# Query and gate projections between the x tiles, and the first chunks loaded in pieces, in a decoder layer on 8 cores

## The chip, the cores and the metric

The kernel runs on the 8 cores of one Trainium2 chip: cores 0 to 3 on one die, 4 to 7 on the other. Each core runs the same program on its own 64 of the 512 rows of the sequence, and nothing is exchanged between cores. The metric is the device time in microseconds (us) of the slowest core. The arithmetic is float32; where a product is made of a rounded high part and a remainder, three matmuls in the float32r form take the place of one.

## The reference

One decoder layer on x (512 rows, 2048 columns):

```
hn = rmsnorm(x) * gain
q, k, v, x_lru, g_lru = split(hn @ w_in)            # 5 x 1024 columns
y_attn = stick_breaking_attention(q, k, v)          # 8 heads of 128, strictly causal
xc = causal depthwise conv of x_lru over 4 rows
r = sigmoid(xc @ w_r + b_r); i = sigmoid(xc @ w_i + b_i)     # block diagonal, 8 blocks of 128
a = exp(8 * r * log_sigmoid(lambda));  h_t = a_t h_{t-1} + sqrt(1 - a_t^2) * i_t * xc_t
y_lru = h * gelu(g_lru)
m = concat(rmsnorm(y_attn), rmsnorm(y_lru)) @ w_out
x = x + rmsnorm(m)
x = x + rmsnorm((silu(hn2 @ w_gate) * (hn2 @ w_up)) @ w_down)    # d_ff 5632
```

## The kernel before

All weights come from HBM in chunks of 1 MB (128 partitions of 8 KB). SyncE (SP) issues them one after the other in the order of a list, `plan` (L69 to L100). Each `use(kind, numbers, start, each)` appends chunks and gives each a due time, the estimated time of its use. A loop at L292 gives every chunk the slot whose last holder has the earliest due time. There are 21 slots: 9 of `ring` from the start, and `late`, `spare` and `wide`, which other data holds at first. A slot that was held has a condition (`before[key]`), and SP waits for it in the order of the list (L331), so a chunk whose slot isn't free holds up all behind it. After the chunk ("gu", 7) SP also waits until all 16 `u_made` are counted (L338) before it loads the residual rows and goes on.

The layer runs in stages, and what each engine does is written out in order.

Stage X makes the recurrent branch. There are 8 x tiles, one per head, of 16 column blocks with three matmuls each (`x_tile`, L358). They read the transposed input xT in two parts, `act_hi` and `act_lo`, and the head's weights wx in two parts, `wx_hi` and `wx_lo`. ScalarE makes the high parts by a copy and VectorE the rest. Both parts of wx have two buffers, so `wx_part(n)` waits until tile n-2 is done (`x_done`). The first two tiles are woven by quarters (q, n): (0,0), (0,1), (1,0), (1,1), (2,0), (3,0), (2,1), (3,1). Then come tile 2, the sums of squares, tile 3, and gates(0); then tiles 4 to 7, each with the `gates` of an earlier head behind it. `conv(n)` on VectorE takes tile n from its bank and makes `xc`; `gates(n)` are two matmuls on it; `gate_values`, `decay` and `mult_root` on ScalarE and `recur` on VectorE make the head's recurrence.

Stage Q/G follows at L541: `own_rows` multiplies this core's 64 rows by w_q (8 chunks) and then by w_g (8 chunks), with gates(5), gates(6) and gates(7) among them. VectorE scales q into `q_sb` (L952), TensorE turns it (L548), and ScalarE copies it to `qT` (L729); g goes the same way through `g_scaled` (L971) and a Gelu on ScalarE (L739).

Stage Z is the scores. `queries_wide(0)` and `queries_wide(1)` multiply `qT` by w_k into 4 banks each; ScalarE copies units 0, 2, 4, 6 out (`wide_part`, L718) and VectorE units 1, 3, 5, 7 (`wide_rest`, L959). Then g is turned (L561), VectorE makes `yl` of it (L973 to L979), and for each of 16 blocks `turn_wide`, a split into `wq_hi` and `wq_lo`, and `scores` follow. Unit 4 takes the bank of the gates, so it waits for the last `ri_ready` (L432). After the scores come the stick-breaking weights, stage U (`weighted` and `attended`), the output projection and the feed-forward network (FFN) in 11 groups of 8 chunks "gu" and 4 chunks "down".

The small loads (the column gains, `prm`, `valid_sb`, and `gates_sb` of 1 MB) are issued by ScalarE between its first copies (L682 to L686).

## Time and profile before

| | |
|---|---|
| time, median of 3 runs | 686.99 us (686.82 to 687.04) |
| the profiled execution: time, span of the slowest core (core 4) | 684.01 us, 682.3 us |
| spans of the 8 cores | 677.6 to 682.3 us |
| TensorE matmuls busy | 558.8 us (82%) |
| VectorE, ScalarE busy | 163.2 us, 165.2 us (24% each) |
| DMA | 209.11 MB, mean 306 GB/s |
| chain that ended last: PE, DMA | 48%, 42% |

The page cuts the span into 40 slices of 17.1 us; a digit is the busy share in tenths (9 is 90% or more):

```profile
PE   0999999998999799979999988786756666666664
DVE  2885676654332711020000000000000000000001
ACT  3762885883225633301000000000000000000001
PEclk9999999999999899887888888888999999999998
DMA  8995312999999999799999999999999999999993
```

In the trace each float32 matmul of `own_rows`, `queries_wide`, the gates and the FFN stands as two records, and each float32r matmul of the x tiles and scores as one. A record's end is modelled: consecutive starts tell the pace, not the length of one record. All times below are from the start of the span of core 4.

### The profile page before, as it was taken

The numbers are of one execution on the slowest core, as the hardware profiler recorded it, in microseconds if no ns is written. First come the engines' busy times: TensorE is split into PE (matmuls) and PEld (weight loads), VectorE is DVE, ScalarE is ACT, GpSimd is POOL, SyncE is SP. The second block draws the span as 40 slices with busy tenths as digits, with TensorE's granted clock in tenths as the row PEclk, the third lists the DMA queues.
The fourth block names the chain that finished last, engine by engine and source line by source line (L and its number), as shares of the span: only waits on it lengthen the run. The fifth ranks groups of instructions, "written<-read, shape, count | busy, mean of one in ns | idle before, by whom it ended". The sixth has DMA issues, their size and how long they took to land.

```text
span 682.3 us, 6087 instructions; the slowest of 8 cores (677.6 to 682.3 us)
## 1 busy us (share of the span) xinstructions
PE 558.8 (82%) x2602; PEld 269.5 (40%) x2602; DVE 163.2 (24%) x240; ACT 165.2 (24%) x207; POOL 4.6 (1%) x21
## 2 busy tenths in 40 slices
PE   0999999998999799979999988786756666666664
PEld 0877776335685588623333322121111111111111
DVE  2885676654332711020000000000000000000001
ACT  3762885883225633301000000000000000000001
POOL 2000000000000000000000000000000000000000
PEclk9999999999999899887888888888999999999998
DMA  8995312999999999799999999999999999999993
GB/s 251 333 329 201 122 62 73 303 349 347 339 346 321 322 341 338 225 347 343 346 348 344 323 344 348 344 350 322 347 339 349 349 328 341 343 350 348 326 340 136
DMA packets 30313, 209.11 MB, mean 306 GB/s; under 512 B 4560, under 2 KB 4560, under 8 KB 4944
## 3 DMA queue, kind: packets, MB, share of 16 engines
q1 hardware_dynamic: 28816, 207.63, 89.2%
q10 hardware_dynamic: 1472, 1.11, 0.6%
q8 instruction: 20, 0.33, 0.2%
q14 instruction: 5, 0.04, 0.0%
HBM read 208.20 MB, written 0.52 MB: 306 GB/s over the span
## 4 chain that ended last, share of the span: by engine, by line
PE 48%; DMA 42%; ACT 4%; DVE 4%; issue 1%; SPq 1%; DVEq 0%; ACTq 0%
DMA late<-w_down 15%; PE z_ps L606 11%; DMA late<-w_in_ffn 10%; DMA ring<-w_in_ffn 10%; PE bank L518 6%; DMA ring<-w_down 4%; PE z_ps L354 4%; PE z_ps L356 4%; PE z_ps L355 4%; DMA ring<-xT 3%; PE bank L354 3%; PE bank L414 3%; PE bank L356 3%; PE bank L355 3%; PE bank L507 2%; PE bank L401 2%
## 5 line engine op out<-in xcount | busy, mean ns | idle before, releaser
L606 PE MATMUL z_ps<-ring,own 128*64 128x512 f32 x288 | 75.5, 657 | 22.0 <-DMA ring<-w_in_ffn 22.0
L606 PE MATMUL z_ps<-late,own 128*64 128x512 f32 x272 | 70.8, 656 | 21.1 <-DMA late<-w_in_ffn 21.1
L354 PE MATMUL z_ps<-act_hi,wx_hi 128*128 128x512 f32 x96 | 39.6, 413 | 17.2 <-DVE act_lo L851 15.6
L518 PE MATMUL bank<-late,h_sb 128*64 128x512 f32 x144 | 37.7, 647 | 14.2 <-DMA late<-w_down 13.2
L606 PEld LDWEIGHTS z_ps<-ring,own 128*64 128x64 f32 x288 | 20.0, 146 | 73.3 <-DMA ring<-w_in_ffn 36.7
L518 PE MATMUL bank<-ring,h_sb 128*64 128x512 f32 x144 | 37.4, 647 | 13.2 <-DMA ring<-w_down 13.2
L606 PEld LDWEIGHTS z_ps<-late,own 128*64 128x64 f32 x272 | 19.4, 147 | 71.2 <-issue 38.2
L821 ACT ACTIVATE silu_sb<-z_ps 128x256 f32<-128x256 f32 x6 | 2.3, 383 | 185.3 <-PE z_ps L421 185.3
L821 ACT ACTIVATE silu_sb<-bank 128x256 f32<-128x256 f32 x5 | 1.9, 383 | 164.5 <-PE bank L421 164.5
L356 PE MATMUL z_ps<-act_hi,wx_lo 128*128 128x512 f32 x96 | 38.2, 398 | 0.0
L355 PE MATMUL z_ps<-act_lo,wx_hi 128*128 128x512 f32 x96 | 38.1, 397 | 0.0
L1099 DVE TENSOR_SCALAR gu_sb<-z_ps,stat 128x512 f32<-128x512 f32 x11 | 8.3, 751 | 116.2 <-PE z_ps L606 116.2
L1102 DVE TENSOR_TENSOR h_sb<-z_ps,silu_sb 128x256 f32<-128x256 f32 x6 | 2.5, 425 | 113.2 <-ACT silu_sb L821 113.2
L1102 DVE TENSOR_TENSOR h_sb<-bank,silu_sb 128x256 f32<-128x256 f32 x5 | 2.1, 425 | 113.2 <-ACT silu_sb L821 113.2
L354 PEld LDWEIGHTS z_ps<-act_hi,wx_hi 128*128 128x128 f32 x96 | 18.5, 193 | 22.7 <-issue 16.1
L606 PE MATMUL z_ps<-wide,own 128*64 128x512 f32 x80 | 22.6, 693 | 4.9 <-DMA wide<-w_in_ffn 4.6
L518 PEld LDWEIGHTS bank<-late,h_sb 128*64 128x64 f32 x144 | 9.8, 144 | 41.3 <-issue 20.6
L354 PE MATMUL bank<-soft_hi,act_hi 128*128 128x512 f32 (+1 forms) x64 | 23.2, 363 | 3.4 <-DVE soft_lo L1030 3.4
L518 PEld LDWEIGHTS bank<-ring,h_sb 128*64 128x64 f32 x144 | 10.1, 145 | 39.7 <-issue 21.5
L414 PE MATMUL bank<-ring,own 128*64 128x512 f32 x112 | 25.1, 596 | 0.0
L518 PE MATMUL bank<-ring,yT 128*64 128x512 f32 x96 | 22.9, 633 | 0.0
L354 PE MATMUL z_ps<-wq_hi,act_hi 128*128 128x512 f32 (+1 forms) x64 | 21.9, 343 | 1.0 <-DVE wq_lo L841 1.0
(210 smaller groups left out, 776.4 us busy)
## 6 DMA issues: line engine op xcount, KB each, us to landing
ring<-w_in_ffn SPq DMA_DIRECT2D x36, 1024.0 KB, 32.9
late<-w_in_ffn SPq DMA_DIRECT2D x34, 1024.0 KB, 32.4
ring<-w_down SPq DMA_DIRECT2D x18, 1024.0 KB, 33.2
late<-w_down SPq DMA_DIRECT2D x18, 1024.0 KB, 32.6
ring<-w_out_rows SPq DMA_DIRECT2D x12, 1024.0 KB, 19.8
wide<-w_in_ffn SPq DMA_DIRECT2D x10, 1024.0 KB, 31.5
ring<-w_x SPq DMA_DIRECT2D x8, 1024.0 KB, 24.8
ring<-w_q SPq DMA_DIRECT2D x8, 1024.0 KB, 11.6
```

Of the source, the lines that this page charges most:

```text
L354: pe.matmul(ps, lh, rh, start=start, stop=False, skip_group_check=shared)
L355: pe.matmul(ps, lh, rl, start=False, stop=False, skip_group_check=shared)
L356: return pe.matmul(ps, ll, rh, start=False, stop=stop, skip_group_check=shared)
L401: mm = pe.matmul(bank[4 + g], gates_sb[:, n, g, :], xc[:, n % 2, :], start=True, stop=True)
L414: mm = pe.matmul(ps[hp * OWN:(hp + 1) * OWN, :], own[:, kt, :], w[:, at:at + NC], start=kt == 0, stop=kt == KT - 1)
L507: mm = pe.matmul(bank[7][hp * OWN:(hp + 1) * OWN, hh * P:(hh + 1) * P], uT[:, kt % 3, row:row + OWN], chunk("v", n)[:, at:at + P], start=k ...
L518: mm = pe.matmul(banks[c // 2][hp * OWN:(hp + 1) * OWN, :], lhs, chunk(kind, n)[:, c * NC:(c + 1) * NC], start=first, stop=last)
L606: mm = pe.matmul(ps[hp * OWN:(hp + 1) * OWN, :], own[:, kt, :], chunk("gu", 8 * i + n)[:, at:at + NC], start=kt == 0, stop=kt == KT - 1)
L821: nc.scalar.activation(silu_sb[:, :, :], gate, ACT.Silu).then_inc(silu_ready, 1)
L1099: nc.vector.tensor_scalar(gu_sb[:, :], bank[i % 2], rstd_ffn, None, ALU.mult).then_inc(gu_out, 1)
L1102: nc.vector.tensor_tensor(h_sb[:, i % 2, :, :], up, silu_sb[:, :, :], ALU.mult).then_inc(h_ready, 1)
```

## The change

The order of the work in the stages X and Q/G is written anew, and so is the list of chunks:

```diff
-    use("wx", range(2, 8), 24, 12)
-    use("q", range(8), 113, 2.4)
-    use("g", range(8), 136, 1.9)
-    use("k", range(4), 155, 2)
-    Z_START, U_START = 163, 236
+    use("wx", [2], 35, 1)
+    use("wx", [3], 47, 1)
+    use("q", range(3), 51, 1.8)
+    use("wx", [4], 66, 1)
+    use("q", range(3, 6), 71, 1.8)
+    use("wx", [5], 82, 1)
+    use("q", [6, 7], 90, 1.8)
+    use("wx", [6], 94, 1)
+    use("g", [0], 94, 1.8)
+    use("wx", [7], 110, 1)
+    use("g", range(1, 4), 111, 1.8)
+    use("g", range(4, 8), 129, 1.8)
+    use("k", range(4), 148, 2)
+    Z_START, U_START = 157, 229
...
         for n in range(2):
             first_free[RING + 8 + n] = (x_done, HEADS)
-            free_at.append(104)
+            free_at.append(144)
```

SP issues the chunks wx 0 and xT 0 in four pieces each (512 columns, 256 KB), every piece with a semaphore of its own, and the small loads behind xT 3:

```diff
+            first_piece(w0, w0_from, 0, wx0_loaded)
+            for n in range(4):
+                first_piece(x0, x0_from, n, xT0_loaded)
+            for n in range(1, 4):
+                first_piece(w0, w0_from, n, wx0_loaded)
             for key in plan:
+                if key in in_pieces:
+                    continue
...
+                if key == ("xT", 3):
+                    sp.dma_start(prm[:, :, 0:PARAMS], lru_params).then_inc(small_loaded, 16)
+                    sp.dma_start(valid_sb[:, :], valid).then_inc(small_loaded, 16)
+                    sp.dma_start(gates_sb[:, :, :, :], gate_w).then_inc(gates_loaded, 16)
```

TensorE (`q` now goes to bank 6 and `g` to bank 7; the sums of squares go to bank 5):

```diff
             later_tile(2)
             input_sums()
+            pe.wait_ge(own_made, 1)
+            own_rows("q", bank[6], range(3))
             later_tile(3, row_scales)
             gates(0)
-            for n in range(4, 8):
-                later_tile(n)
-                gates(n - 3)
-            pe.wait_ge(own_made, 1)
-            pe.wait_ge(in_mean, 1)
-            own_rows("q", bank[6], range(4))
+            own_rows("q", bank[6], range(3, 6))
+            gates(1)
+            later_tile(4)
+            gates(2)
+            own_rows("q", bank[6], [6, 7])
+            own_rows("g", bank[7], [0])
+            gates(3)
+            later_tile(5)
+            gates(4)
+            own_rows("g", bank[7], range(1, 4))
+            pe.wait_ge(q_scaled, 1)
+            turn(bank[6], q_sb, HH, q_turned)
+            later_tile(6)
             gates(5)
-            own_rows("q", bank[6], range(4, 8))
+            own_rows("g", bank[7], range(4, 8))
             gates(6)
-            pe.wait_ge(q_scaled, 1)
-            turn(bank[7], q_sb, HH, q_turned)
-            own_rows("g", bank[6], range(4))
-            gates(7)
-            own_rows("g", bank[6], range(4, 8))
+            later_tile(7)
 
             pe.wait_ge(x_out, HEADS - 1)
             pe.wait_ge(qT_ready, 1)
+            pe.wait_ge(g_scaled, 1)
             queries_wide(0)
+            gates(7)
             pe.wait_ge(x_out, HEADS)
-            pe.wait_ge(g_scaled, 1)
             queries_wide(1)
```

ScalarE copies the pieces of wx 0 and xT 0 as they land. Its order behind coef_ready becomes (`head_values(n)` is gate_values, the three decays and mult_root of head n):

```diff
+            wx_part(4)
+            head_values(0)
+            wx_part(5)
+            head_values(1)
+            wx_part(6)
+            head_values(2)
+            head_values(3)
+            wx_part(7)
+            head_values(4)
+            act.wait_ge(q_turned, 1)
+            nc.scalar.activation(qT, bank[6].rearrange("p (a n) -> p a n", a=HH), ACT.Copy).then_inc(qT_ready, 1)
+            head_values(5)
+            head_values(6)
...
             wide_part(0)
+            head_values(7)
             act.wait_ge(g_scaled, 1)
             nc.scalar.activation(g_sb[:, :], g_sb[:, :], ACT.Gelu_apprx_tanh).then_inc(gelu_ready, 1)
             wide_part(1)
```

VectorE takes the same pieces, and its order becomes (`head(n)` is conv(n + 1), then recur(n)):

```diff
+            wx_rest(4)
+            head(0)
+            wx_rest(5)
+            head(1)
+            wx_rest(6)
+            head(2)
+            until_used(dve, "q", 7)
+            nc.vector.tensor_scalar(q_sb[:, :], bank[6], rstd_own, SCALE, ALU.mult, ALU.mult)\
+                .then_inc(q_scaled, 1)
+            head(3)
+            wx_rest(7)
+            head(4)
+            head(5)
+            until_used(dve, "g", 7)
+            dve.wait_ge(q_turned, 1)
+            nc.vector.tensor_scalar(g_sb[:, :], bank[7], rstd_own, None, ALU.mult).then_inc(g_scaled, 1)
+            recur(6)
+            conv(7)
...
-            recur(HEADS - 2)
+            wide_rest(0)
             recur(HEADS - 1)
-            wide_rest(0)
-            until_used(dve, "g", 7)
-            nc.vector.tensor_scalar(g_sb[:, :], bank[6], rstd_own, None, ALU.mult).then_inc(g_scaled, 1)
             wide_rest(1)
             dve.wait_ge(g_turned, 1)
```

## Rows read from the trace of the kernel before

**Rows 1.** Windows: busy PE, PEld, DVE, ACT, POOL; PE clock, DMA share, GB/s

```profile
102.00:119.00 17.00, 17.00 (x70) 12.02 (x70) 12.27 (x17) 9.24 (x12) 0.00 (x0) 1.00 0.22 69
500.00:600.00 100.00, 64.28 (x270) 17.01 (x266) 3.10 (x5) 0.77 (x2) 0.00 (x0) 1.00 1.00 342
...
280.00:285.00 5.00, 3.68 (x46) 3.21 (x44) 0.71 (x2) 2.72 (x5) 0.00 (x0) 1.00 0.34 96
```

**Rows 2.** Timeline of SP's issues: start, us, what, count

```profile
281.04 0.33 SPq L339 DMA_DIRECT2D resid<-x_own  x1
```

**Rows 3.** Chain of waits, its pieces in the first 42 us

```profile
27.64 2.57 ACT act_hi L642 x4
...
41.58 0.50 PE z_ps L354
```

**Rows 4.** Timeline of TensorE, first matmuls

```profile
18.32 0.63 PE L354 MATMUL z_ps<-act_hi,wx_hi 128*128 128x512 f32 x1
18.74 0.63 PE L355 MATMUL z_ps<-act_lo,wx_hi 128*128 128x512 f32 x1
...
20.63 0.49 PE L354 MATMUL z_ps<-act_hi,wx_hi 128*128 128x512 f32 x1
...
39.59 0.39 PE L356 MATMUL z_ps<-act_hi,wx_lo 128*128 128x512 f32 x1
```

**Rows 5.** Timeline of ScalarE, first 35 us

```profile
8.95 1.91 ACT L642 ACTIVATE wx_hi<-ring 128x2048 fp32r<-128x2048 f32 x1 [6.41 <-DMA ring<-w_x]
16.35 1.89 ACT L642 ACTIVATE wx_hi<-ring 128x2048 fp32r<-128x2048 f32 x1
```

**Rows 6.** Timeline of TensorE, stages Q/G and Z

```profile
117.93 7.09 PE L414 MATMUL bank<-ring,own 128*64 128x512 f32 x32
124.95 1.98 PE L401 MATMUL bank<-xc,gates_sb 128*128 128x512 f32 x4
...
136.60 0.66 PE L421 MATMUL bank<-ident,q_sb 128*128 128x128 f32 x4 [0.73 <-DVE q_sb L952]
...
153.03 2.75 PE L438 MATMUL z_ps<-ring,yT 128*64 128x512 f32 x12
...
158.14 3.65 PE L438 MATMUL bank<-ring,yT 128*64 128x512 f32 x16 [1.50 <-issue]
...
162.67 1.06 PE L453 MATMUL bank<-ident,wide 128*128 128x128 f32 x8 [0.29 <-DVE wide L965]
164.71 0.50 PE L354 MATMUL z_ps<-wq_hi,act_hi 128*128 128x512 f32 x1 [0.98 <-DVE wq_lo L841]
```

**Rows 7.** Timeline of VectorE, conv of tile 6, head 7, start of stage Z

```profile
101.59 2.28 DVE L841 TENSOR_TENSOR wx_lo<-ring,wx_hi 128x2048 fp32r<-128x2048 f32 x1
...
105.09 2.32 DVE L867 SCALAR_TENSOR_TENSOR xc<-xs,prm,xc 128x512 f32<-128x512 f32 x3
...
154.92 0.22 DVE L895 COPY h_own<-t_t 128x64 f32<-128x64 f32 x1
...
161.83 0.69 DVE L965 COPY wide<-bank 128x512 f32<-128x512 f32 x1 [1.03 <-PE bank L438]
...
163.96 1.29 DVE L841 TENSOR_TENSOR wq_lo<-bank,wq_hi 128x512 fp32r<-128x512 f32 x2
```

**Rows 8.** Timeline of ScalarE, head 7

```profile
146.22 0.69 ACT L668 ACTIVATE r_t<-bank,prm 128x512 f32<-128x512 f32 x1 [1.84 <-PE bank L401]
...
150.91 1.28 ACT L680 ACT_TABLE_LOAD   x1
152.20 0.63 ACT L680 ACTIVATE v_t<-v_t 128x512 f32<-128x512 f32 x1
```

**Rows 9.** Windows around an idle TensorE, columns as in rows 1

```profile
228.00:230.00 2.00, 0.00 (x0) 0.00 (x0) 1.31 (x4) 1.94 (x4) 0.00 (x0) 1.00 0.73 209
...
232.00:234.00 2.00, 2.00 (x8) 1.63 (x9) 0.88 (x2) 2.00 (x3) 0.00 (x0) 0.50 1.10 340
234.00:236.00 2.00, 2.00 (x10) 1.82 (x10) 1.40 (x1) 1.26 (x2) 0.00 (x0) 0.75 0.99 299
```

More of the change, by code:

```diff
@@ L197, in decoder_layer @@
         wx_split = sem("wx_split")
+        wx0_high = sem("wx0_high")
+        wx0_split = sem("wx0_split")
+        wx0_loaded = [sem(f"wx0_loaded{n}") for n in range(4)]
+        xT0_loaded = [sem(f"xT0_loaded{n}") for n in range(4)]
         xT_high = sem("xT_high")
@@ L682, in _ @@
             act.dma_start(gains[:, :], col_gains).then_inc(gains_loaded, 16)
-            wx_part(0)
-            act.dma_start(prm[:, :, 0:PARAMS], lru_params).then_inc(small_loaded, 16)
-            act.dma_start(valid_sb[:, :], valid).then_inc(small_loaded, 16)
-            act.dma_start(gates_sb[:, :, :, :], gate_w).then_inc(gates_loaded, 16)
+            wx0_part(0)
             act.wait_ge(gains_loaded, 16)
             xT_part(0)
+            for q in range(1, 4):
+                wx0_part(q)
             wx_part(1)
@@ L843, in wx_rest, with wx0_rest @@
             def wx_rest(n):
-                dve.wait_ge(wx_high, n + 1)
+                dve.wait_ge(wx_high, n)
                 rest(wx_lo[:, n % 2, :], chunk("wx", n), wx_hi[:, n % 2, :], wx_split)
+            def wx0_rest(q):
+                dve.wait_ge(wx0_high, q + 1)
+                cols = slice(q * NC, (q + 1) * NC)
+                rest(wx_lo[:, 0, cols], chunk("wx", 0)[:, cols], wx_hi[:, 0, cols], wx0_split)
             def xT_rest(q):
@@ L895, in recur_on @@
                 nc.vector.tensor_copy(h_own[:, n, :], t_t[:, u, CORES - 1::CORES]).then_inc(lru_done, 1)
-            wx_rest(0)
+            wx0_rest(0)
             dve.wait_ge(gains_loaded, 16)
             xT_rest(0)
+            for q in range(1, 4):
+                wx0_rest(q)
             wx_rest(1)
@@ L945, in _, with head @@
             conv(0)
-            for n in range(HEADS):
-                if n + 4 < HEADS:
-                    wx_rest(n + 4)
-                if n == HEADS - 2:
-                    until_used(dve, "q", 7)
-                    nc.vector.tensor_scalar(q_sb[:, :], bank[6], rstd_own, SCALE, ALU.mult, ALU.mult)\
-                        .then_inc(q_scaled, 1)
+            def head(n):
                 if n + 1 < HEADS:
                     conv(n + 1)
-                if n < HEADS - 2:
-                    recur(n)
+                recur(n)
+            wx_rest(4)
[16 more added lines that the diff above has]
+            conv(7)
             def wide_rest(dc):
```

57 lines of the change are left out of this document (30 added, 27 removed).

## The prediction

> **What bounds the kernel now.** I read the slices first. TensorE and the DMA are each near full for long stretches, but not the same ones. The windows make it sharper: from 500 to 600 us the DMA is full (share 1.00, 342 GB/s) while TensorE is busy 64 of 100 us; from 102 to 119 us it is the other way round, TensorE full and the DMA at 0.22 [rows 1]. So the FFN is bound by its weights, and the first 280 us by the compute chain. The join of the two decides what a saved microsecond is worth. From 280 to 285 us the DMA share is only 0.34 [rows 1]: all that could be fetched has been. At 281.04 us SP issues the residual rows, which wait for the sixteenth `u_made` [rows 2], and every chunk from ("gu", 8) on stands behind them in SP's order. That leaves 80 gu and 44 down chunks, 124 x 1.049 MB = 130 MB, at 342 GB/s 380 us, or 661 us before the tail of 20 us. The end therefore moves one for one with the moment at which TensorE makes the sixteenth `u_made`. From the first matmul of the scores at 164.71 us [rows 6] on, the stages up to there are untouched, and the list of waits names no DMA that TensorE waited for in them. So I compare one event: the first matmul of the scores.
>
> It splits in three: tile 2 starts at 41.58 us [rows 3]; the wide queries start at 153.03 us, 111.45 later; the scores start at 164.71 us, 11.68 after that [rows 6].
>
> **The change: the start.** TensorE starts its second group, (0,1), at 20.63 us [rows 4], when wx 1 is split; that took 4.28 us from 16.35 us, the start of the high copy [rows 5]. The pieces let group (0,0) start long before that, at about 8 us, since wx 0 was whole at 8.95 us [rows 5]. But (0,1) still needs wx 1, which stands behind the same 2 MB. Its landing isn't shown; it lies between 8.95 us plus two chunks at 342 GB/s (3.07 us each), 15.1 us, and 16.35 us. Group (0,1) then starts at 19.4 to 20.6 us, and TensorE, done with (0,0) at about 13 us, idles some 6 us. The seven groups from there take 19.2 us (20.63 to 39.59 and one matmul) [rows 4], so the stream ends at 38.6 to 39.8 us.
>
> What that idle stretch costs is a clock. The first matmuls follow each other at 0.42 us (18.32, 18.74) [rows 4], that is 1.2 GHz, the later ones at 0.23 us, 2.4 GHz. Around 228 us TensorE was idle for 2 us and little busy on either side, and the granted clock was then 0.50 for 2 us and 0.75 for 2 us [rows 9]: 2 x 0.50 + 2 x 0.25 = 1.5 us lost. I expect the same behind the 6 us gap, 1.5 to 2 us (ten matmuls by 0.2). The Trainium skill says the same in "TensorE: Matmul & The Clock Gate" (the HAM clock gate): idleness throttles the array to half rate and only activity lifts it; by that rule an early start followed by a hole buys nothing. So tile 2 starts at 40.1 to 41.8 us; I take 40.9, a gain of 0.7. If the clock holds, it starts at 38.6 at best, a gain of 3.0.
>
> The small loads on SP's queue stand ahead of wx 2. Before, none of them stood in that queue; gates_sb alone is 1 MB, 3.07 us. xT 3 landed by 27.64 us [rows 3], or up to 3 us earlier now that the small loads don't run beside it; wx 2 then lands at about 31 to 34 us, and its copy waits for tile 0 anyway. I price it at 0, between -1 (less traffic beside xT) and +3 (the many small packets of `prm` block the queue). The split copies of wx 0 cost ScalarE and VectorE four starts instead of one, beside waiting for wx 1: 0.
>
> **The middle.** Tile 2 to the start of the wide queries holds the same TensorE work in another order, without gates(7), which moves behind (1.92 to 1.98 us) [rows 6]; and the 0.73 us in which the turn of q waited for its scaling [rows 6] goes, because q_scaled now comes a tile earlier. 111.45 - 1.92 - 0.73 = 108.8 us. One wait is new. gates(3) needs conv(3), which on VectorE stands behind the rest of wx 6, and wx 6 may be copied only when tile 4 is done. From that moment: the copy 1.89 us [rows 5], then from the rest of wx to the end of conv 101.59 to 107.41, 5.82 us [rows 7], and 0.3 for three hand-offs: 8.0 us. TensorE meanwhile has gates(2) and three chunks of own rows, 1.95 + 3/4 x 7.02 (117.93 to 124.95) [rows 6] = 7.2 us. So it waits 0.8 us; 0 to 1.2. Before, every conv had a whole tile beside it. The other gates have their tile or 5 us of own rows beside them and wait for nothing. q, g and k chunks: SP now frees slots tens of us ahead of their use, 0. Middle: 109.6 us.
>
> **The tail.** This is where the change pays. Before, TensorE still had 7 us of g rows behind gates(7), and these hid head 7's recurrence: it ended at 155.14 us, when the wide queries had hardly begun [rows 7]. Now the x tile of head 7 is the last big piece of TensorE, and behind it VectorE and ScalarE must do, one after the other:
>
> conv(7), 3.8 us (the 5.82 above less 2.2 for the rest of wx [rows 7], and 0.15 until it starts); gates(7), 1.98 us [rows 6]; from the first sigmoid at 146.22 us [rows 8] to the end of the recurrence at 155.14 us [rows 7], 8.92 us (three table loads of ScalarE in the whole chain are inside it or beside it); `wide_rest(1)`, two copies of 0.69 us [rows 7], now behind recur(7) on VectorE; yl, 162.52 to 163.96 us, 1.44 us [rows 7]; wq_lo and the hand-off to the scores, 0.75 us (163.96 to 164.71) [rows 6, 7]; 0.1 for hand-offs. Sum: 18.3 us from the end of tile 7 to the scores, against 11.7 before. ScalarE's branch is as long: the square root ends at +6.6 us behind the sigmoid's start (152.83 - 146.22) [rows 8], then a table load of 1.28 us, the Gelu and two wide copies, about 1.9 us, 9.8 against VectorE's 10.3. Of the 18.3 us TensorE works some 11 (wide queries, gates(7), turns) and idles the rest, most of it in one stretch behind `queries_wide(1)`.
>
> The Trainium skill ("ScalarE: Activation LUTs", What ACT_TABLE_LOAD costs) prices a switch of tables at about 2.66 us with its drain. In this trace the load takes 1.28 us and the square root starts 0.01 us behind it (150.91, 152.20) [rows 8], so the sum goes by 1.28; by the page's figure the branch through sigmoid, exp, root and Gelu would be an estimated 4 us longer.
>
> **Behind the tail.** The idle stretch of 3.5 us behind the wide queries, with a turn and another 1.2 us idle after it, is like the one at 228 us. I expect the same 1.5 us of lost clock [rows 9] in the first scores, where TensorE has no slack; 0 to 2.
>
> **The sum.** Scores start after tile 2: 109.6 + 18.3 = 127.9 us, before 123.1: +4.8. Start -0.7, clock in the scores +1.5: +5.6 us. The profiled execution took 684.01 us (span 682.3), so it would take 689.6; the median of the runs is 3.0 us above it, 686.99, and I put the same 5.6 on it: 692.6 us, 0.8% slower.
>
> **Rivals.**
> 1. The array keeps its full clock in both gaps. For: the waits of 0.73 and 1.50 us in stages Q/G and Z [rows 6] cost no clock, the matmuls behind them kept their pace. Against: rows 9, and both gaps are longer. Then +4.8 - 2.2 = +2.6: 689.6 us.
> 2. The tail is hidden, and the kernel is faster. If the recurrence of head 7 did not stand ahead of `wide_rest(1)` and of the Gelu in effect, only TensorE's own work would count behind tile 7: wide queries, gates and turn, 162.67 - 153.03 = 9.64, less its waits of 1.50 and 0.29 [rows 6], and 1.95 for gates(7): 9.8 us. Tile 7 ends at 40.9 + 109.6 = 150.5, so the wide turn would start at 160.3 instead of 162.67: -2.3, 684.7 us. It decides from the point where the chain above is under 9.8 us; it is 16.1 to the wide turn by the rows. Rows against it are many; for it only that I may have misread an order.
> 3. The DMA's idle time at 102 to 119 us (share 0.22) [rows 1] is filled and comes off the end, some 30 us or more: 655 us. Against: the empty queue at 281 us [rows 1, 2]; what is fetched earlier only waits for that moment.
> 4. The small loads block the queue and wx 2 comes up to 3 us late: 695.6 us.
> 5. The start gains its 3.0 us, the clock holds and the wait at gates(3) stays away: +1.0, no measurable difference, 688 us.
>
> **Chances and range.** Forecast 0.55, rival 1 0.22, rival 2 0.11, rival 3 0.02, rival 4 0.05, rival 5 0.05. A difference of 0.2% (1.4 us) is about what can be told from none: faster 0.13, same 0.06, slower 0.81. The range takes in rival 1, the unknown start and rival 4: 688.6 to 695.5 us. Below it lie rivals 2, 3 and 5, with 0.18.
>
> **What would show it.** The first matmul before 10 us, then a hole until about 20; tile 2 at 40 to 41.5; a wait of under 1 us ahead of gates(3); the end of tile 7 at 150 to 151; 18 us from there to the scores at 169 to 171; a granted clock of 0.5 behind 166 us; and SP's issue of the residual rows at about 286 or 287 us. I am wrong if the scores start before 165 us, or if they start later and that issue doesn't.

## The result, and the profile after

The changed kernel takes 715.89 us (median; 713.6 to 717.29 in 8 runs), the kernel before, run beside it, 687.15 us (686.82 to 688.71 in 8 runs): ratio 1.0413, 95% interval 1.0396 to 1.043. It is slower, as forecast, but by 28.7 us where 5.6 were forecast, and outside the range. On nearly every chip some executions of either kernel have one or more pairs of cores, (0,1), (2,3) and so on, at over 705 us; where that is the exception, the ratios below leave such executions out. The profiled execution took 715.38 us with a span of 713.6.

The page of the changed kernel, slowest core (6): the span, then busy tenths in 40 slices of 17.8 us, TensorE's granted clock, and the DMA.

```profile
span 713.6 us, 6104 instructions; the slowest of 8 cores (709.6 to 713.6 us)
...
PE   2699999999699979997999766666666666666664
...
PEclk9688888888799989998899999999999999999998
DMA  7999366444934999979999999999999999999994
```

The PEclk row is the news. In the x tiles, slices 3 to 10, it reads 8, a granted clock of 0.81; the kernel before had 1.00 at 102 to 119 us [rows 1]. The same columns (busy PE, PEld, DVE, ACT, POOL; clock, DMA share, GB/s) for the changed kernel, core 6:

```profile
18.00:22.00 4.00, 0.00 (x0) 0.00 (x0) 0.06 (x1) 1.91 (x1) 0.00 (x0) 0.50 0.98 326
...
30.00:32.00 2.00, 2.00 (x11) 1.65 (x10) 2.00 (x4) 2.00 (x3) 0.00 (x0) 1.00 1.05 336
32.00:34.00 2.00, 2.00 (x9) 1.69 (x8) 1.97 (x2) 2.00 (x2) 0.00 (x0) 0.81 1.02 324
...
140.00:160.00 20.00, 20.00 (x73) 11.42 (x73) 6.43 (x12) 7.69 (x9) 0.00 (x0) 0.81 0.53 184
...
280.00:285.00 5.00, 5.00 (x44) 4.26 (x40) 1.00 (x1) 0.72 (x2) 0.00 (x0) 1.00 1.01 346
310.00:315.00 5.00, 5.00 (x54) 4.43 (x54) 0.00 (x0) 1.37 (x2) 0.00 (x0) 1.00 0.07 28
500.00:600.00 100.00, 64.08 (x272) 17.21 (x268) 2.77 (x5) 1.15 (x3) 0.00 (x0) 1.00 1.00 340
```

TensorE idles at 18 to 22 us, restarts at half clock at 24.29, is at full clock again at 30 us, and from 32 us on stays at a granted 0.81 to the end of the x tiles. All eight cores show the fall, between 28 and 32 us. Core 6 has the latest restart: on the other seven it comes at 18.9 to 21.5 us, behind a hole of some 6 us and not of 9. From 500 to 600 us nothing has changed against rows 1. The empty queue that stood at 280 us [rows 1] now stands at 310 us: the join of the two halves has moved.

TensorE's timeline of the same core (start, duration; in brackets the idle time before, and what ended it):

```profile
10.70 0.76 PE L386 MATMUL z_ps<-act_hi,wx_hi 128*128 128x512 f32 x1 [10.70 <-DVE act_lo L906]
...
24.29 0.80 PE L386 MATMUL z_ps<-act_hi,wx_hi 128*128 128x512 f32 x1 [9.21 <-DVE wx_lo L891]
24.88 0.63 PE L387 MATMUL z_ps<-act_lo,wx_hi 128*128 128x512 f32 x1
...
46.93 0.43 PE L386 MATMUL z_ps<-act_hi,wx_hi 128*128 128x512 f32 x1
...
175.58 3.38 PE L470 MATMUL z_ps<-ring,yT 128*64 128x512 f32 x12
...
195.11 0.79 PE L386 MATMUL z_ps<-wq_hi,act_hi 128*128 128x512 f32 x1 [0.56 <-DVE wq_lo L891]
```

Group (0,1) starts at 24.29 us (20.63 before [rows 4]; as means over the eight cores 20.8 and 19.9), tile 2 at 46.93 with matmuls 0.26 us apart (41.58 [rows 3], 0.23 apart), the wide queries at 175.58 (153.03 [rows 6]), the scores at 195.11 (164.71 [rows 6]). And SP's issues:

```profile
6.02 0.71 SPq L363 DMA_DIRECT2D ring<-w_x  x1
...
12.06 11.99 SPq L366 DMA_DIRECT2D valid_sb<-valid  x1
...
314.10 0.33 SPq L371 DMA_DIRECT2D resid<-x_own  x1
```

The residual rows are issued at 314.10 us, 281.04 before [rows 2]: 33.1 us later, and the span is 31.3 us longer. From that issue to the end it is 399.5 us now and was 401.3. The reading of the bound holds; what went wrong lies ahead of it.

### The profile page after: what moved, and what is told of

The parts are those of the page before. It is cut to its first block, busy times and chain, and to the rows that moved or that the text cites. A ratio compares the mean times of both kernels' runs of the same rounds, so it can differ in the third digit from the quotient of the medians.

```text
span 713.6 us, 6104 instructions; the slowest of 8 cores (709.6 to 713.6 us)
## 1 busy us (share of the span) xinstructions
PE 564.2 (79%) x2602; PEld 280.8 (39%) x2602; DVE 163.6 (23%) x243; ACT 165.7 (23%) x210; POOL 4.6 (1%) x21
## 4 chain that ended last, share of the span: by engine, by line
PE 47%; DMA 44%; ACT 4%; DVE 3%; SPq 1%; issue 1%; DVEq 0%; ACTq 0%
DMA ring<-w_in_ffn 9%; DMA late<-w_in_ffn 9%; DMA late<-w_down 9%; DMA wide<-w_in_ffn 9%; PE z_ps L646 7%; PE z_ps L386 5%; PE z_ps L388 5%; PE z_ps L387 5%; PE bank L446 5%; DMA ring<-w_down 5%; PE bank L550 4%; PE bank L386 3%; PE bank L388 3%; PE bank L387 3%; PE bank L433 2%; PE bank L539 2%
## 5 line engine op out<-in xcount | busy, mean ns | idle before, releaser
L646 PE MATMUL z_ps<-ring,own 128*64 128x512 f32 x288 | 70.4, 614 | 34.7 <-DMA ring<-w_in_ffn 34.6
L646 PE MATMUL z_ps<-late,own 128*64 128x512 f32 x272 | 64.2, 602 | 23.1 <-DMA late<-w_in_ffn 23.1
L386 PE MATMUL z_ps<-act_hi,wx_hi 128*128 128x512 f32 x96 | 43.6, 455 | 19.9 <-DVE act_lo L906 10.7
L550 PE MATMUL bank<-late,h_sb 128*64 128x512 f32 x144 | 34.8, 603 | 16.0 <-DMA late<-w_down 15.0
L550 PE MATMUL bank<-ring,h_sb 128*64 128x512 f32 x144 | 34.2, 601 | 15.3 <-DMA ring<-w_down 15.3
L388 PE MATMUL z_ps<-act_hi,wx_lo 128*128 128x512 f32 x96 | 42.0, 438 | 0.0
L387 PE MATMUL z_ps<-act_lo,wx_hi 128*128 128x512 f32 x96 | 42.0, 437 | 0.0
L446 PE MATMUL bank<-ring,own 128*64 128x512 f32 x128 | 34.8, 703 | 0.0
L386 PEld LDWEIGHTS z_ps<-act_hi,wx_hi 128*128 128x128 f32 x96 | 21.3, 222 | 25.1 <-issue 11.3
L891 DVE TENSOR_TENSOR wx_lo<-ring,wx_hi 128x2048 fp32r<-128x2048 f32 (+1 forms) x11 | 18.8, 1708 | 28.4 <-ACT wx_hi L682 28.4
L550 PEld LDWEIGHTS bank<-ring,h_sb 128*64 128x64 f32 x144 | 9.4, 136 | 39.8 <-issue 20.0
```

Source lines behind the costliest of these rows:

```text
L386: pe.matmul(ps, lh, rh, start=start, stop=False, skip_group_check=shared)
L387: pe.matmul(ps, lh, rl, start=False, stop=False, skip_group_check=shared)
L388: return pe.matmul(ps, ll, rh, start=False, stop=stop, skip_group_check=shared)
L446: mm = pe.matmul(ps[hp * OWN:(hp + 1) * OWN, :], own[:, kt, :], w[:, at:at + NC], start=kt == 0, stop=kt == KT - 1)
L550: mm = pe.matmul(banks[c // 2][hp * OWN:(hp + 1) * OWN, :], lhs, chunk(kind, n)[:, c * NC:(c + 1) * NC], start=first, stop=last)
L646: mm = pe.matmul(ps[hp * OWN:(hp + 1) * OWN, :], own[:, kt, :], chunk("gu", 8 * i + n)[:, at:at + NC], start=kt == 0, stop=kt == KT - 1)
```

## The experiments

They ran in five batches, each on one chip beside the kernel before. Beside each ratio I count the pairs of cores over 705 us, as with the changed kernel they are the rule on two chips. "The fall" is the fall of the granted clock to 0.81 in the x tiles.

**First batch: the order, the start, and the hole, each alone.**

`order_only`: the new order of chunks and its new list, with the old start (first chunks whole, small loads on ScalarE's queue).

```
-        in_pieces = (("wx", 0), ("xT", 0))
+        in_pieces = ()
...
-                if key == ("xT", 3):
-                    sp.dma_start(prm[:, :, 0:PARAMS], lru_params).then_inc(small_loaded, 16)
...
+            act.dma_start(prm[:, :, 0:PARAMS], lru_params).then_inc(small_loaded, 16)
```

> The new order of the x tiles, q and g and its list of chunks, with the start as it was: wx 0 and xT 0 whole, small loads issued by ScalarE. Theory A (the start lowers the clock, the order does not): the granted clock stays 1.00 from 20 to 160 us; tile 2 starts at 41.6 us as before; the scores start 4.8 us later than before (middle 109.6, tail 18.3), or up to 6.3 with lost clock behind the idle tail; ratio 1.007 to 1.010, 692 to 694 us. Theory B (own rows between x tiles are what lowers the clock): 0.81 in the x tiles, over 705 us.

Ratio 1.0119 (1.0086 to 1.0152), with the x tiles at clock 1.00. Core 3, TensorE:

```profile
98.26 1.98 PE L413 MATMUL bank<-xc,gates_sb 128*128 128x512 f32 x4 [0.91 <-DVE xc L898]
...
158.44 3.65 PE L450 MATMUL bank<-ring,yT 128*64 128x512 f32 x16 [1.45 <-ACT i_t L692]
165.63 1.12 PE L433 MATMUL bank<-ident,q_sb 128*128 128x128 f32 x4 [3.54 <-ACT q_sb L766]
167.28 1.94 PE L465 MATMUL bank<-ident,wide 128*128 128x128 f32 x8 [0.54 <-DVE wide L1008]
```

and the windows behind it:

```profile
165.00:170.00 5.00, 3.27 (x13) 2.50 (x14) 4.19 (x8) 2.74 (x5) 0.00 (x0) 0.52 1.00 306
170.00:175.00 5.00, 5.00 (x18) 4.61 (x19) 0.58 (x1) 0.44 (x1) 0.00 (x0) 0.50 0.75 293
```

The tail of the prediction stands here piece by piece: the wait of 0.91 us at gates(3), one of 3.54 us for the Gelu behind head 7's chain, and half clock behind it. The order alone costs about 8 us, somewhat more than the forecast of the whole change, and it does not bring the 0.81.

`start_only`: the old order with the new start.

```
-            own_rows("q", bank[6], range(3))
             later_tile(3, row_scales)
             gates(0)
+            for n in range(4, 8):
+                later_tile(n)
+                gates(n - 3)
...
+            own_rows("q", bank[6], range(4))
```

> The order and list of before, with the new start: the pieces, and the small loads behind xT 3 on SP. Theory A (the start lowers the clock): granted clock 0.81 from about 30 us through the x tiles, tile 2 at 45 to 46 us instead of 41.6, ratio 1.03 to 1.04 (some 20 us for the clock over 120 us of matmuls and 4 us for the late tile 2). Theory B (the order does it): clock 1.00, and at most the 4 us of the late start, ratio 1.006 or less.

Ratio 1.0014 (0.999 to 1.0038), where theory A expected 1.03 to 1.04. On all eight cores the clock is at half for 7 to 10 us around the restart, until 24.6 to 29.6 us, and 1.00 behind it (on core 3 half once more for 3.4 us, behind a wait of 3 us). Of its pairs 4 of 40 are over 705 us, of the kernel before 11 of 100 on this chip.

`held_start`: the changed kernel, its first matmul held until wx 1 is split, so without an early group and a hole.

```
+            pe.wait_ge(wx_split, 1)
             for q, n in ((0, 0), (0, 1), (1, 0), ...
```

> The changed kernel, but TensorE's first matmul waits until wx 1 is split, so that there is no early group and no hole; TensorE starts once at about 24 us and goes on. Theory A1 (the early group followed by an idle stretch and a second start is what brings the 0.81): clock 1.00 in the x tiles, ratio 1.012 to 1.020 (7 us of tail and order, 4 to 7 us of late start), 696 to 700 us. Theory A2 (the pieces or the small loads on SP do it in another way, by the DMA or by bringing the cores into step): 0.81 stays and the ratio is 1.04 or more.

Ratio 1.0148 (1.0123 to 1.0173), x tiles at 1.00, 2 of 40 pairs over 705 us. All of the change but the early start costs some 10 us on this chip, not 29; the changed kernel itself was not run on it.

`early_burst`: the kernel before, with matmuls of no use (the unit matrix by itself) at the start, ahead of its first group.

```
+            for _ in range(16):
+                pe.matmul(bank[7][:, 0:P], ident[:, :], ident[:, :], start=True, stop=True)
```

> The kernel before, with 16 extra matmuls of the unit matrix (128 x 128) on TensorE in the first 8 us, into a bank that is not in use; nothing else is changed, so TensorE works for some 4 us, idles some 8 us and starts the x tiles as before. Theory A1 (burst, hole, second start): granted clock 0.81 in the x tiles and 20 us more, ratio about 1.03. If what matters is that the early matmuls are real, dense ones or the DMA pattern: no change, ratio 1.000.

694.02 to 722.47 us in 4 runs, three of them with a pair over 705, so no ratio. The profiled one had half clock in the first x tiles, on core 0 until 21.6 us, and 1.00 behind it, and 0.81 only from 161 us on, in cores 0, 1, 6 and 7: not the picture of the changed kernel. It settles nothing.

**Second batch: is it the chip, and which part.**

`changed_again`: the changed kernel unaltered, on another chip.

> The changed kernel itself, unaltered, beside the kernel before on this chip. Theory C (the 0.81 in the x tiles belongs to the change): it is there again, SP issues the residual rows about 314 us, ratio 1.04. Theory D (the change costs 10 to 11 us in the order and the start, the 0.81 comes and goes with the chip and the execution): where the clock is 1.00 in the x tiles, the residual rows go out at about 292 us (281.0 + 8.2 of the order alone + 2.8 of the start alone), and the ratio is 1.013 to 1.017.

Ratio 1.0433 (1.0381 to 1.0486), from two of its six executions. But in the profiled execution cores 0 and 1 kept 1.00 in the x tiles, with the residual rows at 293.53 and 289.04 us and spans of 693.6 and 689.5, while cores 2 to 7 fell to 0.81 at about 31 us, with 307.6 to 311.2 us and spans of 709 to 716. Windows of core 0, then of core 2:

```profile
60.00:100.00 40.00, 40.00 (x166) 24.14 (x164) 25.71 (x35) 22.37 (x24) 0.00 (x0) 1.00 0.75 252
```

```profile
60.00:100.00 40.00, 40.00 (x143) 25.45 (x139) 22.58 (x32) 16.38 (x19) 0.00 (x0) 0.81 0.68 228
```

One execution shows both prices: some 10 us without the fall, some 30 with it, and it comes by pairs of cores.

`pieces_only`: old order, small loads on ScalarE's queue, only the first two chunks in pieces.

```
+            first_piece(w0, w0_from, 0, wx0_loaded)
+            for n in range(4):
+                first_piece(x0, x0_from, n, xT0_loaded)
+            for n in range(1, 4):
+                first_piece(w0, w0_from, n, wx0_loaded)
```

> The kernel before with only the chunks wx 0 and xT 0 in pieces; the small loads stay on ScalarE's queue. If the pieces are what makes the start late: the first 10 us move 1.4 to 1.6 MB instead of 2.0 to 2.4, group (0,1) starts at 21.5 to 24 us instead of 20.6, and behind the hole its matmuls run at half clock. If the small loads on SP do it: group (0,1) at 20.6 us or earlier.

Cores 0 and 1 at 0.81 in the x tiles (residual rows at 308.2 and 305.9 us), the others at 1.00 (281.5 to 286.9). So the fall needs neither the new order nor SP's small loads. wx 1 was split at 23.1 us in the mean of the cores (before 19.8): the pieces do make the start late. 5 of 12 pairs were over 705 us, of the kernel before 2 of 28; with no execution free of such a pair there is no ratio.

`small_on_sp`: the kernel before, only the small loads moved to SP behind xT 3.

```
+                if key == ("xT", 3):
+                    sp.dma_start(prm[:, :, 0:PARAMS], lru_params).then_inc(small_loaded, 16)
+                    sp.dma_start(valid_sb[:, :], valid).then_inc(small_loaded, 16)
+                    sp.dma_start(gates_sb[:, :, :, :], gate_w).then_inc(gates_loaded, 16)
```

> The kernel before with whole chunks, and only the small loads moved to SP behind xT 3. If they are harmless as priced: wx 1 lands by 16.4 us, group (0,1) at 20.6 us or up to 1 us earlier, xT 3 1 to 3 us earlier than 27.6 us, tile 2 at 39.8 to 41 us. If their small packets block the queue ahead of wx 2: tile 2 later than 42 us.

The run without a pair over 705 took 686.19 us (before 688.2 to 691.9 in such runs); no hole, 1.00 in the x tiles, residual rows at 277.9 to 283.7 us.

`order_mended`: `order_only` with TensorE's cover (other work for it while head 7's chain runs) put back behind tile 7, conv(3) ahead of the rest of wx 6 on VectorE, g's scaling behind conv(7) there, and TensorE's wait for that scaling moved to where g is needed.

```
             later_tile(7)
+            own_rows("g", bank[7], [5, 6])
+            gates(7)
+            own_rows("g", bank[7], [7])
```

> The order-only kernel with two edits: g chunks 5 to 7 go behind tile 7 (gates(7) between 6 and 7), and conv(3) goes ahead of the rest of wx 6 on VectorE. If the loss of the order is TensorE's idle time in the tail and ahead of gates(3): 5.3 + 0.8 us less than order_only and no half clock behind it, so residual rows at 281 to 282 us and ratio 0.997 to 1.002. If it is something else (the interleaving itself, the new list of chunks): 288 us or more, ratio over 1.008.

Ratio 1.0136 (1.0094 to 1.0178), where 0.997 to 1.002 was expected. Tile 7 ended 6.5 us earlier than in `order_only` (mean of the cores), and nothing came of it. Timeline of core 6: TensorE, then VectorE, then ScalarE.

```profile
149.78 3.65 PE L413 MATMUL bank<-xc,gates_sb 128*128 128x512 f32 x4 [2.01 <-DVE xc L901]
...
168.43 1.11 PE L433 MATMUL bank<-ident,q_sb 128*128 128x128 f32 x4 [3.54 <-ACT q_sb L769]
...
145.95 0.22 DVE L929 COPY h_own<-t_t 128x64 f32<-128x64 f32 x1
146.09 0.68 DVE L895 TENSOR_TENSOR xs<-bank,row_scale 128x512 f32<-128x512 f32 x1
...
157.91 0.60 ACT L665 ACTIVATE wide<-z_ps 128x512 f32<-128x512 f32 x1 [1.12 <-PE z_ps L452]
...
159.82 0.69 ACT L695 ACTIVATE r_t<-bank,prm 128x512 f32<-128x512 f32 x1
```

conv(7) starts at 146.09 us, right behind the end of recur(6), though tile 7 was there at 144.12. Head 7's first sigmoid starts at 159.82 us, behind the two copies of `wide_part(0)`, which wait for wide queries that TensorE starts only behind gates(7) and the last g chunk. I had mended TensorE's order, and for head 7 the order that the change wrote for ScalarE and VectorE still held the tail.

**Third batch: the tail mended, the pieces timed.**

`head7_first`: `order_mended` with conv(7) ahead of recur(6) on VectorE and head 7's values ahead of `wide_part(0)` on ScalarE.

```
-            recur(6)
-            conv(7)
+            head(6)
...
-            wide_part(0)
             head_values(7)
+            wide_part(0)
```

> The mended new order with head 7's work moved up: VectorE does conv(7) ahead of recur(6), ScalarE does head_values(7) ahead of wide_part(0). Start as in the kernel before. Theory (the tail is head 7's chain over VectorE and ScalarE, and what stands ahead of each of its links there; in the mended order conv(7) ended 2 us late behind recur(6), and head_values(7) stood behind two copies of wide_part(0)): conv(7) starts within 0.5 us of tile 7's end, gates(7) does not wait over 0.5 us, the compare scores start about 162 to 166, SP's residual issue at 281 to 285, ratio to the kernel before 0.997 to 1.004. Rival (ScalarE has no room: whatever comes first there, the copies of wide_part(0) or head 7's values, delays the other, and TensorE waits for it): ratio 1.008 to 1.014 as the mended order gave.

Ratio 1.002 (1.0003 to 1.0038), residual rows at 279.4 to 286.1 us. Core 5, VectorE, ScalarE, TensorE:

```profile
144.22 0.69 DVE L895 TENSOR_TENSOR xs<-bank,row_scale 128x512 f32<-128x512 f32 x1 [6.00 <-PE bank L368]
...
150.44 0.69 ACT L695 ACTIVATE r_t<-bank,prm 128x512 f32<-128x512 f32 x1
...
163.22 0.50 PE L366 MATMUL z_ps<-wq_hi,act_hi 128*128 128x512 f32 x1 [0.98 <-DVE wq_lo L871]
```

Against `order_mended` two engines' lists changed and TensorE's not at all: the sigmoid comes some 9 us earlier, the scores start at 162.8 to 167.1 us on the eight cores instead of 170.3 to 174.2, in the mean 8.2 us earlier, and 8 us are back. With that the tail is shown, and the other q and g places of the new order cost almost nothing. They bring nothing either. Whether the two lines would do it without TensorE's cover was not run.

`pieces_timed`: `pieces_only` again, in more runs.

> The old order with the first chunks in pieces, the small loads on ScalarE's queue; the first matmul group starts as soon as its first piece is split, then TensorE has a hole until wx 1 is split. Theory (the start with an early group, a hole and a restart is what brings the granted 0.81 in the x tiles): several pairs of cores show x tiles at 0.81 from about 30 us and a residual issue at 300 to 310; ratio 1.01 to 1.04. Rival (it takes the denser new order besides, and one profile of the pieces alone was chance): all cores at 1.00 in the x tiles, ratio 0.998 to 1.005.

Ratio 1.0038 (1.0021 to 1.0055), 3 of 40 pairs over 705 us: here the fall was rare. In the profiled execution one pair had it. Windows of core 0, then of core 4:

```profile
18.00:22.00 4.00, 0.00 (x0) 0.00 (x0) 0.38 (x2) 1.91 (x1) 0.00 (x0) 0.52 0.95 313
...
30.00:34.00 4.00, 4.00 (x19) 3.34 (x18) 3.88 (x6) 4.00 (x6) 0.00 (x0) 1.00 0.94 320
...
60.00:100.00 40.00, 40.00 (x147) 31.28 (x147) 23.43 (x37) 21.24 (x22) 0.00 (x0) 0.81 0.23 86
```

```profile
18.00:22.00 4.00, 0.00 (x0) 0.00 (x0) 0.93 (x1) 1.91 (x1) 0.00 (x0) 0.50 0.98 335
...
30.00:34.00 4.00, 4.00 (x19) 3.30 (x18) 3.97 (x5) 4.00 (x3) 0.00 (x0) 1.00 0.98 334
...
60.00:100.00 40.00, 40.00 (x165) 30.65 (x164) 28.26 (x38) 23.76 (x27) 0.00 (x0) 1.00 0.28 101
```

Same program, same hole (9.3 and 8.8 us on cores 0 and 4), same restart, same moment; one pair falls and the other does not. The hole is no sufficient cause.

`pieces_held`: the same with the first matmul held for wx 1, as in `held_start`.

> pieces_timed with one wait more: TensorE's first matmul waits until wx 1 is split, so the loads come in the same pieces at the same times but there is no early group and no hole. Theory (early group and hole bring the 0.81): clock 1.00 in the x tiles on all cores, tile 2 some 2 us later than in pieces_timed at full clock, residual issue 284 to 288, ratio 1.003 to 1.010, below pieces_timed. Rival (the loads in pieces, or the slower first transfers, bring it): the same share of core pairs at 0.81 as in pieces_timed, ratio 1.01 to 1.04.

Ratio 1.0112 (1.0079 to 1.0144); all cores at 1.00 in the profiled execution, but 2 of 20 pairs over 705 us. Too few of either to tell the theories apart, and holding costs 5 us more than the hole.

`small_sp_timed`: `small_on_sp` again, in more runs.

> The kernel before with one edit: the three small loads (parameters, valid, gate weights) are issued by SP behind the plan's xT 3, no longer by ScalarE behind its first copy; first chunks whole, old order. Theory (ScalarE's copies of xT 0 and wx 1 come earlier by the issues that it is rid of, and nothing of SP's waits for it): ratio 0.996 to 1.000. Rival (the issue of the small loads holds SP while its ring has free slots, and the later chunks come late): ratio 1.002 to 1.006, with tile 2 or 3 later than before.

Ratio 0.9994 (0.9978 to 1.001). SP, core 7:

```profile
5.61 13.24 SPq L341 DMA_DIRECT2D valid_sb<-valid  x1
...
19.54 8.36 SPq L338 DMA_DIRECT2D ring<-w_x  x5
```

The small load of `valid` does hold SP, for 13.24 us, and wx 2 is issued at 19.54 us instead of behind 4.8. It costs nothing, as wx 2 can't be copied before tile 0 is done.

**Fourth batch: control and three ways around it, on one chip.**

`changed_control`: the changed kernel unaltered.

> The changed kernel unaltered, as the control of the three runs beside it on this chip: they differ from it in one thing each. Both theories expect what two chips gave: most pairs of cores with x tiles at a granted 0.81, ratio about 1.04. Should it come out at 1.01 to 1.02 here, the fall of the clock depends on the chip, and the three beside it are read against that.

Ratio 1.012 (1.0086 to 1.0154), and in the profiled execution the x tiles at 1.00 on all cores; 3 of 44 pairs over 705 us, of the kernel before 9 of 76. This is the changed kernel without the fall, and so the run by which the prediction's steps can be read. A window of core 2 (columns as above), then its TensorE:

```profile
60.00:100.00 40.00, 39.09 (x158) 23.44 (x157) 29.52 (x40) 25.19 (x27) 0.00 (x0) 1.00 0.83 266
```

```profile
20.14 0.79 PE L386 MATMUL z_ps<-act_hi,wx_hi 128*128 128x512 f32 x1 [5.01 <-DVE wx_lo L891]
...
98.67 1.98 PE L433 MATMUL bank<-xc,gates_sb 128*128 128x512 f32 x4 [0.91 <-DVE xc L922]
...
151.62 2.80 PE L470 MATMUL z_ps<-ring,yT 128*64 128x512 f32 x12
...
166.05 1.11 PE L453 MATMUL bank<-ident,q_sb 128*128 128x128 f32 x4 [3.54 <-ACT q_sb L789]
...
170.20 0.79 PE L386 MATMUL z_ps<-wq_hi,act_hi 128*128 128x512 f32 x1 [0.56 <-DVE wq_lo L891]
```

`hole_filled`: the changed kernel with matmuls of no use behind group (0,0).

```
+                if (q, n) == (0, 0):
+                    for _ in range(36):
+                        pe.matmul(bank[7], wx_hi[:, 0, 0:P], act_hi[:, 0, :], start=True, stop=True)
```

> The changed kernel with 36 matmuls of no use (into a bank that is free then) behind the first group, so that TensorE works on through most of the hole between about 15 and 24 us instead of idling; everything else, the new order and the pieces too, is the same. Theory (the idle stretch and the restart at half clock bring the 0.81): clock 1.00 from 14 to 26 us and in the x tiles, spans per pair 690 to 702, ratio 1.010 to 1.018. Rival 1 (the early start, more columns in the first 40 us, brings it, hole or not): x tiles at 0.81 as in the control, ratio 1.035 to 1.045. Rival 2 (loads in pieces or SP's small loads): as rival 1.

Ratio 1.0104 (1.0015 to 1.0194). The fill takes away the half clock at the restart: on core 2 the matmuls of (0,1) follow each other at 0.23 us from their first on. The very first matmuls, of (0,0), still follow at 0.43 us, half clock. (The granted-clock column reads 1.00 there, as it does ahead of the first change that a core's record holds; the pace tells.) The x tiles are at 1.00 on all cores; cores 0 and 1 fell to 0.81 only at 164 us. As the control kept its clock too, this decides nothing on the 0.81. Of the change's 8 us the fill gives back at most a little.

`held_again`: as `held_start`.

> The changed kernel with TensorE's first matmul held until wx 1 is split, as in the held start before, now beside the control on one chip. Theory (early group and hole bring the 0.81): ratio 1.012 to 1.018, no more pairs at 0.81 than the kernel before shows. Rival (the new order with loads in pieces and small loads on SP brings it): pairs at 0.81 as in the control, ratio 1.035 to 1.045.

Ratio 1.0148 (1.0062 to 1.0235), as on the first chip tried; 1 of 16 pairs over 705 us.

`start_again`: as `start_only`.

> The old order with the new start (pieces, early group, hole, small loads on SP), now beside the control. Theory (the start alone brings the 0.81): a share of pairs at 0.81 like the control's, ratio 1.02 to 1.04 where it falls. Rival (start and new order are both needed: in the old order TensorE stands still for 0.73 us before turn q and the x tiles stall more at their start, and the clock recovers or holds): no more pairs at 0.81 than the kernel before, ratio 1.000 to 1.004 as on the first chip tried.

Ratio 1.0012 (0.9982 to 1.0041), 3 of 40 pairs over 705 us. On the same chip the changed kernel gave 1.012: the order is where those 8 us are.

**Fifth batch: one more chip.**

`changed_last` and `last_filled`: the changed kernel, and `hole_filled`, unaltered.

> The changed kernel unaltered once more, on whatever chip this is, as the control of last_filled. Two chips gave 1.041 and 1.043 with most pairs of cores at 0.81 in the x tiles, one gave 1.012 with 41 of 44 pairs at full clock. Both theories expect one of these two numbers here; 1.04 would let the run beside it decide.

> The changed kernel with 36 matmuls of no use behind the first group, which fill the hole. If the control falls to 0.81: the theory that the hole and the restart at half clock bring it expects x tiles at 1.00 and a ratio of 1.010 to 1.018; the rival (TensorE's denser work as such, in the new order with an early start) expects 0.81 as in the control and 1.035 to 1.045, or more, as the fill adds to the work. If the control stays at full clock, both expect 1.010 to 1.014 and the question stays open.

`changed_last`: 696.05, 720.4, 695.44 and 715.61 us, 2 of 16 pairs over 705; `last_filled`: 694.86 to 696.35 us in 4 runs, 0 of 16, ratio 1.0118 (1.0095 to 1.0141); the kernel before 0 of 28. Without its hole the kernel stayed clear, but 2 against 0 of 16 can be chance. In the profiled executions, both with x tiles at 1.00 on all cores, the residual rows came at 290.3 us in the mean of the eight cores in `changed_last` and at 289.3 in `last_filled`: of the 2 us of half clock at the restart that the fill takes away, about 1 arrives there.

**The pairs of cores over 705 us, by chip** (in the profiled executions that had them, the clock was 0.81 either in the x tiles or, in `hole_filled` and `early_burst`, behind them):

| chip | before | changed | of its parts |
|---|---|---|---|
| of the result | 0 of 32 | 32 of 36 | |
| batch 1 | 11 of 100 | | order 4 of 44, start 4 of 40, held 2 of 40, burst 4 of 16 |
| batch 2 | 2 of 28 | 19 of 24 | pieces 5 of 12, order mended 0 of 16, small loads 1 of 8 |
| batch 3 | 1 of 100 | | head 7 first 1 of 44, pieces 3 of 40, pieces held 2 of 20, small loads 0 of 40 |
| batch 4 | 9 of 76 | 3 of 44 | start 3 of 40, held 1 of 16, filled 1 of 16 |
| batch 5 | 0 of 28 | 2 of 16 | filled 0 of 16 |

## Why the prediction was wrong in size

It compared one event and split the way there in three, with the clock behind it as a fourth term. Here is each as a mean over the eight cores of a profiled execution (us). "Full clock" is `changed_control`, on another chip; `changed_last`, on a third, gives the same four steps within 0.5 us.

| step | before | forecast | full clock | changed (result) |
|---|---|---|---|---|
| tile 2 starts | 40.39 | -0.7 | +1.9 | +3.5 |
| tile 2 to the wide queries | 111.46 | -1.9 | -1.3 | +17.2 |
| wide queries to the scores | 11.67 | +6.6 | +6.9 | +7.8 |
| scores to the residual rows | 116.56 | +1.5 | +2.2 | +2.3 |
| residual rows issued | 280.08 | +5.6 | +9.7 | +30.7 |

**The missing term: a granted clock of 0.81.** The last two columns differ by 21.0 us, 18.5 of them in the x tiles, where matmuls 0.26 us apart replace matmuls 0.23 apart. The prediction knew two levels, half and full, from the idle stretch at 228 us, and took for granted that the x tiles, which rows 1 show at 1.00, stay there. No term and no rival held a clock that falls while TensorE is at work. The row to start from was on the page of before: its PEclk slices read 8 and 7 from about 290 to 480 us, in the FFN, where the DMA is the bound and a lower clock costs nothing. In the trace (kernel before, core 4):

```profile
400.00:420.00 20.00, 16.73 (x62) 4.45 (x60) 0.42 (x1) 0.38 (x1) 0.00 (x0) 0.81 1.01 345
```

I did not ask what such a clock would cost in the x tiles, where TensorE is the bound: 0.262 against 0.227 us per matmul, 15% of some 120 us.

The Trainium skill ("TensorE: Matmul & The Clock Gate", Seeing it yourself) states a limiter of peak current that takes a whole die to 13/16 of the clock once three of its cores run dense matmuls. The level agrees, 0.81. Its extent here does not: in `changed_again` cores 2 and 3 were at 0.81 and cores 0 and 1 of the same die at 1.00, and the kernel before ran its x tiles on all eight cores at 1.00. By that rule the kernel before would have had 0.81 in its x tiles too, and the change would not have paid for it.

What brings the fall is not settled. Shown: it comes by pairs of cores; it depends on the chip, with 32 of 36 and 19 of 24 pairs on two chips and 3 of 44 and 2 of 16 on two others; every profiled execution that had it from the start of the x tiles on had the first chunks in pieces; and the new order by itself doesn't raise the share of slow pairs (4 of 44, 0 of 16 and 1 of 44). Whether the order adds to what the pieces bring is open: on the one chip with both, 19 of 24 pairs of the changed kernel and 5 of 12 of the pieces alone. The kernel before has slow pairs too (11 of 100 and 9 of 76), but none of those executions was profiled, so where their clock fell is not known. Only argued: that the early group, the hole and the restart bring it. For this speaks that the held start and the filled hole showed no x tiles at 0.81 in any profiled execution. But neither of them ran on a chip where the fall is the rule, and in `pieces_timed` pairs with the same hole kept their clock. The fall's 21 us are what the changed kernel pays on some chips and not on others.

**The start: +1.9 instead of -0.7.** The prediction added up, for tile 2: group (0,1) 0.6 us earlier, 1.7 us for the half clock, and, without naming it, 1.8 us less for a wait. Measured, before against control, as means of the cores: +0.9, +2.25 and -1.25.

First, group (0,1) starts 0.9 us later (20.8 against 19.9). The failed step is the landing of wx 1, taken by bytes, "behind the same 2 MB", with the split priced at 0. In the DMA records the first 2 MB go in 256 packets of 8 KB before, 0.42 us each, and in 1024 packets of 2 KB with pieces, 0.134 us each: 6.7 against 8.6 us of the 16 DMA engines' time. The windows say the same, kernel before (core 4), then control (core 2):

```profile
0.00:10.00 10.00, 0.00 (x0) 0.00 (x0) 0.00 (x0) 2.33 (x2) 4.60 (x21) 1.00 0.65 199
```

```profile
0.00:10.00 10.00, 0.06 (x1) 0.09 (x1) 1.65 (x3) 3.70 (x5) 5.15 (x21) 1.00 0.71 168
```

Over the eight cores the DMA moves 220 GB/s before and 156 in the control, at the same busy share of 0.71. SP also issues wx 1 later, at 5.0 instead of 1.7 us, as eight pieces stand ahead of it; but since the DMA was no less busy, the rows speak for the small packets as the cause and not the issues. wx 1 was split at 19.8 us before; with pieces alone at 23.1 (`pieces_timed`), with small loads on SP alone at 19.0 (`small_sp_timed`), with both at 20.7 (`changed_control`). So the pieces cost 3.3 us with the small loads on ScalarE's queue and 1.7 with them on SP's.

Second, the seven groups from there take 21.43 us instead of 19.18: 2.25 for the half clock, priced at 1.5 to 2. On core 2 of the control it holds from 20.14 to 24.6 us.

Third, TensorE waited 1.3 us before the change ahead of tile 2 for VectorE's rest of wx 2; on core 4 the stream ended at 39.8 us and tile 2 started at 41.58 [rows 3, 4]. The prediction let tile 2 start at the end of the stream and so took this wait as gone. In the control it is gone (0.1 us left), because the stream ends 3.1 us later. Had the sum kept the wait, the forecast's gain of 0.7 us at the start would have been a loss of 1.1, and of rival 5's 3.0 us 1.2 would be left.

The Trainium skill ("DMA: Bandwidth & Descriptors", Rules for kernel authors) asks for at least 1 MiB in one DMA for full bandwidth. The pieces are a quarter of that, and the trace agrees with its 156 against 220 GB/s.

**The small loads: priced at 0, measured 0** (0.9994). Rival 4 is out, though its mechanism, an issue that holds the queue, is in the trace with 12.6 to 13.2 us (`small_sp_timed`), and 9.7 to 13.3 in the changed kernel.

**The middle: -1.9 forecast, -1.3 measured.** 110.15 us where 109.6 was forecast. The new wait at gates(3) is there with 0.91 us (0.8 forecast). At 0.81 it is gone, as a slower TensorE gives VectorE its time. The remaining 0.5 us I can't place.

**The tail: +6.6 forecast, +6.9 measured.** The chain conv, gates, recurrence, `wide_rest(1)`, yl is as summed. `head7_first` shows it from the other side, as it takes the 8 us away. It also tells more than the prediction did: cover on TensorE alone is not what the tail lacked, for `order_mended` gave it and gained nothing. What counts besides is which engine has what ahead of head 7's next link.

**The clock behind the tail: +1.5 forecast, +2.2 measured**, with a granted clock of 0.50 at 165 to 175 us (`changed_control`, core 2). Rival 1, full clock in both gaps, is out.

**Rivals 2, 3 and 5.** The tail is not hidden in the change as written. The DMA's idle time is no help: its share at 310 to 315 us is 0.07, so what came earlier only waited for the same moment. The start gained nothing.

Without the fall the ratio of 1.012 puts the kernel at 695.4 us (1.012 x 687.15; 693.1 to 697.7 by its interval), at the very top of the range. There the start (2.6 us too low), the clock behind the tail (0.7), the middle (0.6) and the tail (0.3) all missed to the same side. The direction was right and the tail's working too; the start was wrong in sign; and the largest term, the granted clock in the x tiles, was missing.

## What to carry to other kernels

When work is moved between engines' lists, follow the last item's chain over every engine and ask what stands ahead of each link there: TensorE's order mended gave nothing here, until two lines had moved on two other engines. Splitting a transfer to start sooner can make it slower and delay the next one: look at the size and time of its packets. When a step is moved earlier, look for the wait that already stands behind it, and say whether the sum keeps it. And a forecast for a dense stretch on all cores should hold a case for a lower granted clock, with its price, whenever the profile shows such a level anywhere.

## What was not expected of the hardware

- The granted clock of the same program differs between chips: x tiles at 0.81 on all eight cores of the profiled execution on one and at 1.00 on all eight on another, with 32 of 36 and 3 of 44 pairs of cores over 705 us. It falls by pairs of cores within a die.
- It falls some microseconds after it was full, with TensorE busy all the while: on core 6 1.00 at 30 to 32 us, 0.81 from 32 us to the end of the x tiles. In the kernel before, the x tiles ran at 1.00 and the FFN, with TensorE less busy (16.7 of 20 us at 400 to 420 us), at 0.81.
- The same 2 MB took 6.7 us of the 16 DMA engines in packets of 8 KB and 8.6 us in packets of 2 KB.
- The issue of one small load, `valid`, held SP for 9.7 to 13.3 us on the eight cores of the changed kernel and 12.6 to 13.2 us in `small_sp_timed`, though the load ahead of it, `prm`, took about 0.7 us. What it waited for, the trace doesn't show.
